# One SiLU of the next head moved on ScalarE, in the DeltaNet stage of a hybrid decoder layer

## The diff under test

The SiLU of the next head's convolved queries (`pass_silu(h1, 0)`) leaves its place behind the last weight split of the head and goes to the end of level 3 of the six levels (0 to 5), ahead of the copy that takes the next head's values out of PSUM. It still waits for the same convolution. Nothing else is changed: no operation is added or removed.

```diff
@@ -890,6 +890,7 @@
                     if more and i == 2:
                         split_high(h1, 4)
                     if more and i == 3:
+                        pass_silu(h1, 0)
                         take(h1, 2)
                     if not more and i == 3:
                         keep_last(2)
@@ -897,7 +898,6 @@
                 a.activation(nwT[:], B[:], ACT.Copy).then_inc(w_ready, 1)
                 if more:
                     split_high(h1, 5)
-                    pass_silu(h1, 0)
                     pass_silu(h1, 1)
                 else:
                     keep_last(3)
```

## The computation

```python
xp = jnp.concatenate([conv_buf.astype(qkv_pre.dtype), qkv_pre], axis=1)
conv = xp[:, 0:T] * conv_w[0]
for i in range(1, CONV_W):
    conv = conv + xp[:, i:i + T] * conv_w[i]
q, k, v = jnp.split(jax.nn.silu(conv), [DN_HEADS * DN_DK, 2 * DN_HEADS * DN_DK], axis=-1)
q = _l2n(q.reshape(B, T, DN_HEADS, DN_DK)) * (DN_DK ** -0.5)
k = _l2n(k.reshape(B, T, DN_HEADS, DN_DK))
...
kb = kc * bc[..., None]
lower = jnp.where(idx[:, None] > idx[None, :],
                  jnp.einsum('nbhcd,nbhsd->nbhcs', kb, kc) * decay, 0.0)
rhs = jnp.concatenate([vc * bc[..., None], kb * jnp.exp(gc)[..., None]], axis=-1)
sol = lax.linalg.triangular_solve(lower, rhs, left_side=True, lower=True, unit_diagonal=True)
...
S, o = lax.scan(step, s0, (qc, kc, u, w, gc, qk))
```

## Where the time went without the edit

| what | value |
|---|---|
| median of 3 runs | 1872.95 us (1869.58 to 1875.84) |
| the profiled execution, its own time | 1869.58 us |
| its span in the trace | 1868.1 us |
| TensorE matmul busy | 1654.8 us, 89% |
| VectorE busy | 745.2 us, 40% |
| ScalarE busy | 551.0 us, 29% |
| GpSimd busy | 163.0 us, 9% |
| one head, by the repeat of ScalarE's rows | 65.9 us |

### One profiled run, no edit

The page is one execution under the profiler, slowest core; times in us unless marked ns, Lnnn a source line. Parts: engine busy times, 40 slices in busy tenths (PEclk is TensorE's granted clock), DMA queues, the critical chain, the costliest instruction groups (busy, mean ns, idle before and its releaser), DMA issues. The chain is left out here.

```text
span 1868.1 us, 30126 instructions
## 1 busy us (share of the span) xinstructions
PE 1654.8 (89%) x11733; PEld 1458.7 (78%) x11733; DVE 745.2 (40%) x1290; ACT 551.0 (29%) x890; POOL 163.0 (9%) x177
## 2 busy tenths in 40 slices
PE   4899999999999899968689899889894999997996
PEld 2599899989988798857564454459893999997996
DVE  1245554655555213323333344343527233332223
ACT  3243343333333222100023233241224333331222
POOL 0012312321232202100000000000000000000000
PEclk9899999999999968978869899989997999998997
DMA  6332213203222153456423343353212333332211
GB/s 191 113 80 76 71 34 90 67 23 90 67 84 63 34 153 91 142 179 183 140 85 104 117 146 107 119 178 117 68 45 91 90 90 90 90 90 93 93 62 46
DMA packets 228784, 181.72 MB, mean 97 GB/s; under 512 B 8662, under 2 KB 221135, under 8 KB 228521
## 3 DMA queue, kind: packets, MB, share of 16 engines
q1 hardware_dynamic: 203530, 161.83, 28.8%
q10 hardware_dynamic: 25184, 18.96, 3.3%
HBM read 166.31 MB, written 23.02 MB: 101 GB/s over the span
## 5 line engine op out<-in xcount | busy, mean ns | idle before, releaser
L704 PE MATMUL dn_pg<-proj_xh,dn_wh 128*128 128x260 f32 x832 | 179.6, 291 | 6.1 <-DVE dn_wl L1003 5.7
L704 PE MATMUL dn_pg<-proj_xl,dn_wh 128*128 128x260 f32 x832 | 179.1, 291 | 0.0
L704 PE MATMUL dn_pg<-proj_xh,dn_wl 128*128 128x260 f32 x832 | 175.6, 288 | 0.0
L251 PE MATMUL gu_ps<-fh_xh,gu_wh 128*128 128x260 f32 x704 | 142.3, 283 | 19.1 <-DVE gu_wl L310 19.1
L251 PE MATMUL gu_ps<-fh_xh,gu_wl 128*128 128x260 f32 x704 | 142.4, 284 | 0.0
L251 PE MATMUL gu_ps<-fh_xl,gu_wh 128*128 128x260 f32 x704 | 142.1, 284 | 0.0
L704 PEld LDWEIGHTS dn_pg<-proj_xh,dn_wh 128*128 128x128 f32 x832 | 131.0, 190 | 7.5 <-DVE dn_wl L1003 6.8
L704 PEld LDWEIGHTS dn_pg<-proj_xl,dn_wh 128*128 128x128 f32 x832 | 130.9, 190 | 0.0
L704 PEld LDWEIGHTS dn_pg<-proj_xh,dn_wl 128*128 128x128 f32 x832 | 130.5, 190 | 0.0
L251 PEld LDWEIGHTS gu_ps<-fh_xh,gu_wh 128*128 128x128 f32 x704 | 109.2, 190 | 19.5 <-issue 19.5
L251 PEld LDWEIGHTS gu_ps<-fh_xh,gu_wl 128*128 128x128 f32 x704 | 109.0, 189 | 0.0
(11 more groups left out here) (472 smaller groups left out, 3347.2 us busy)
## 6 DMA issues: line engine op xcount, KB each, us to landing
all_ring<-in_w_gu SPq DMA_DIRECT2D x44, 512.0 KB, 5.0
all_ring<-in_w_in SPq DMA_DIRECT2D x32, 512.0 KB, 6.9
att_ada<-in_w_ada SPq DMA_DIRECT2D x16, 1024.0 KB, 5.3
fd_ring<-in_w_down SPq DMA_DIRECT2D x8, 1408.0 KB, 6.4
all_ring<-in_w_in SPq DMA_DIRECT2D x10, 1024.0 KB, 5.9
fr_ada<-in_w_ada SPq DMA_DIRECT2D x8, 1024.0 KB, 8.7
dn_xs<-in_w_in SPq DMA_DIRECT2D x16, 512.0 KB, 3.8
all_ring<-in_cmp_w ACTq DMA_DIRECT2D x16, 512.0 KB, 4.4
```

The source lines that it names most:

```text
L251: last = pe.matmul(self.ps[:, j, c, 0:HALF], w[:, j, k, :], x[:, k0 + k, c * HALF:(c + 1) * HALF], start=(k0 + k == 0 and w is self.wh and ...
L704: last = pe.matmul(pg[:, j, c, 0:HALF], w[:, j, k, :], x[:, k, c * HALF:(c + 1) * HALF], start=(k == 0 and term == 0), stop=(k == KD - 1 a ...
```

## Expected

The prediction took TensorE to set the pace, ScalarE having no time inside a hop. A delay of 1.85 us times seven heads, 13.0 us, added to 1872.95 us gave 1886 us, range 1878 to 1891.

## On the chip

New time over old: 1.0141, so slower.

The changed kernel takes 1898.28 us (median of 4, 1897.7 to 1899.24), the kernel before 1871.44 us (median of 4, one run more than in the table above). The ratio is 1.0141, with a 95% interval of 1.012 to 1.0161: 26.8 us slower, where the prediction had 13.0 us (1886, range 1878 to 1891). The profiled execution took 1901.74 us, with a span of 1900.3 us, 32.2 us more than the span before; it was 3.5 us slower than the median, so its sums come out somewhat larger than 26.8 us. The mean granted clock of TensorE was 0.923 to 0.927 of full speed in all five executions of the changed kernel, and 0.931 in the profiled execution of the kernel before.

What follows compares the result with a forecast made beforehand.

Steps and rivals of the forecast that it cites:

- Nothing is won where the SiLU was: End of head: taking about 1.9 us out ahead of ScalarE's 6.81 us wait for the scan's matmuls only lengthens that wait.
- The table load moves along with the SiLU: End of level 3: after Exp and copies, the 1.28 us load comes along, then the SiLU, 0.55 to 0.6 us.
- The copy that TensorE waits for starts 1.85 us later: Level 4: copy to `X` starts at 371.15 us, 1.85 us later; the matmul starts near 371.7 instead of 369.85.
- TensorE's fills would cover at most 0.16 us more: Ahead of level 4's matmul by `X`: `X` ends at 369.69 us, so TensorE's in-order fills hide at most 0.16 us more.
- Nothing later in the head gives it back: Rest of the head after level 4's copy to `X`: no slack takes back the 1.85 us.
- The sum, 13.0 us: Whole kernel: 1.85 us times seven heads with a successor is 13.0 us, from 1872.95 to 1886 us.
- something that might rise and help: Later stages: granted clock rises after the pauses, one way the time stays at about 1873 us; same had chance 0.08.
- The rival scenarios: Level 4: gap given back, about 1873 us (same 0.08); or SiLU without load in the hop, 4 us (no separate chance).

## Looking back

### Why the prediction had the direction and missed the size

**The main cause of the outcome.** The load of ScalarE's table (1.28 us) and the SiLU stood ahead of a copy that TensorE waits for, and TensorE, which had no idle time there, paused for 1.67 us in each of seven heads. This cost 1.93 us per head directly, and the granted clock of TensorE fell from 2.4 to 1.2 GHz behind the pause in five of seven heads of the profiled execution, which cost about as much again (19.3 us beside 13.5 us there). With eight extra matmuls in each pause and ScalarE's delay unchanged, the kernel took 1.0076 times the time before (1.0048 to 1.0104) instead of 1.0141 (1.012 to 1.0161), and every head took 67.85 to 68.00 us instead of up to 75.27 us. The difference of the two ratios, 0.65% or about 12 us, is what the fallen clock cost in the timed runs; the other 0.76% or about 14 us is the delay. The mean granted clock of whole executions says the same: 0.923 to 0.927 in all five of the changed kernel, 0.931 or 0.932 in all four with the extra matmuls, and 0.929 to 0.936 in 20 of the kernel before.

**Nothing is won where the SiLU was: right.** ScalarE's wait for the scan's matmuls grew from 6.81 to 8.76 us.

**The table load moves along with the SiLU: right.** It stands directly ahead of the SiLU and takes 1.28 us. With the load taken out of the hop and the SiLU left in it, the ratio was 1.002 (1.0 to 1.0039); with the load and a SiLU of one column (0.20 us) in the hop and the real SiLU at its old place, 1.0079 (1.0054 to 1.0105). The load is the greater part.

**The copy that TensorE waits for starts 1.85 us later: right, 0.1 us short.** It was 1.95 us; the load doesn't overlap with the end of the copy ahead of it. The prediction also saw that TensorE's fills would cover at most 0.16 us more, but took nothing off for it. They covered 0.11 us, the matmuls started 1.83 us later, and their eight records then took 0.10 us longer than before. That 1.85 us per head came so near to the 1.93 us measured is in part luck: these small errors cancel. The Trainium skill, "ScalarE: Activation LUTs", section "What ACT_TABLE_LOAD costs", gives about 1283 ns for the load and 1380 ns for a drain, 2.66 us in all. The trace agrees on the load (1.28 us), but not on the drain: the load started as the copy ahead of it ended, at 310.53 us, and the SiLU 0.01 us after the load.

**Nothing later in the head gives it back: right.** TensorE's wait at the end of the head is 11.0 us over seven heads in both kernels.

**The sum, 13.0 us: here it failed.** The prediction took 1.85 us in each of seven heads as the whole cost. That is the price of the pauses at full clock, which was measured at 13.6 us (the heads with TensorE kept at work, 475.26 against 461.64 us). The prediction added nothing for what TensorE does after a pause. It considered the granted clock only as something that might rise and help. In the changed kernel the clock fell to 0.50 behind the pause, and a head lost 1.6 us in the mild cases and 7.4 us in the two worst, where it stayed at 0.50 for some 17 us. The trace before had the sign of it, though not the price: two of its seven heads have 0.97, and in one of them the clock fell to 0.57 in the stretch from 263 us, behind two stretches in which TensorE had been busy for 1.07 and 1.35 of 2 us at the end of a head. Such a fall cost its head 0.16 us, a tenth of what the mildest one cost in the levels. The Trainium skill, "TensorE: Matmul & The Clock Gate", section "What's actually happening", says that the throttled state is the default and that activity releases it. The traces agree in part: with the pause filled by matmuls every stretch around it stayed at 1.00, but in the two worst heads TensorE was busy for 1.31 to 2.00 of every 2 us and the clock stayed at 0.50 for some 17 us all the same.

**Why the range was too narrow.** Its upper end, 1891, allowed 5 us for surprises. The rival scenarios were all cheaper than the forecast; a second cost on top of the pause had no place in the range.

**What stays open.** The clock didn't fall after each pause: in five of seven heads with 1.67 us, in one of seven with 1.23 us, in none in the hop with 0.26 us, by one profiled execution each. The length of the pause isn't all of it: the wait of 1.57 us at the end of each head stands in all six kernels, and the clock fell behind it in 6 of 42 heads only. What decides whether it falls, and what makes it last 3 to 4 us in one head and some 17 us in another, wasn't isolated.

### What to carry to other kernels

Before moving an operation on an engine that looks idle, find the next instruction behind it that the bottleneck engine waits for: moved by two instructions, from ahead of that copy to behind it, the same SiLU and table load went from 26.8 us to nothing (ratio 0.9996, 0.9978 to 1.0015). A function whose table isn't loaded brings the load along, here two thirds of the delay. Where TensorE is nearly always busy at full clock, price a new pause twice, by its length and by matmuls at half the clock behind it, and make the range wide enough on that side. What a fall costs depends on the place: 1.6 to 7.4 us among densely packed matmuls, 0.16 us where TensorE has idle time anyway.

### What the runs showed of the hardware

- A pause of 1.67 us in a stream of matmuls was enough for the granted clock to fall to 0.50 in five of seven cases. Then 10 to 12 matmul records filled 2 us instead of 20, and the clock stayed down for up to some 17 us although TensorE was mostly busy. A wait of 1.57 us at the end of a head was followed by a fall in 6 of 42 cases over six kernels, and in the kernel before that cost 0.16 us each time.
- Matmuls that computed nothing of use (eight calls, 1.89 us) kept the clock at 1.00 where TensorE had paused, and made the kernel 12 us faster than with the pause.
- Matmuls that started as soon as ScalarE's copy was there took 1.10 us for their eight records instead of 1.00, at full clock. Their first weight load started together with them (both at 313.28 us), where it started 0.11 us ahead of them in the kernel before (369.74 and 369.85 us). With the extra matmuls ahead of them, and no pause, it was 1.10 us too.
